# Delta-rule products on four array quarters, turns as products, own outputs centred, HGRN2's past as one sum

**Profiler page.** The page is one execution under the profiler, slowest core; times in us unless marked ns, Lnnn a source line. Parts: engine busy times, 40 slices in busy tenths (PEclk is TensorE's granted clock), DMA queues, the critical chain, the costliest instruction groups (busy, mean ns, idle before and its releaser), DMA issues.

```text
span 561.8 us, 11671 instructions; the slowest of 8 cores (537.1 to 561.8 us)
## 1 busy us (share of the span) xinstructions
PE 507.0 (90%) x4932; PEld 408.8 (73%) x4932; DVE 238.3 (42%) x493; ACT 197.0 (35%) x383; POOL 59.7 (11%) x61
## 2 busy tenths in 40 slices
PE   4699979988999999878799999998699899998995
PEld 2698767866988766667688886867578699848952
DVE  3664262756423522583532322373554665301112
ACT  6652242672323005576222210524416113302112
POOL 1404440400300302200000201100000000000000
PEclk9989998999999999996799999999688888887887
DMA  8670120300200020250010110204973330096000
GB/s 237 204 221 22 55 93 19 88 26 1 54 28 2 24 92 21 56 149 1 4 38 2 27 54 1 76 1 129 327 267 103 111 104 12 24 315 260 2 0 37
DMA packets 13238, 46.19 MB, mean 82 GB/s; under 512 B 1601, under 2 KB 1793, under 8 KB 11650
## 3 DMA queue, kind: packets, MB, share of 16 engines
q1 hardware_dynamic: 12898, 44.40, 25.4%
q0 software_dynamic: 288, 1.05, 0.7%
HBM read 44.92 MB, written 0.52 MB: 81 GB/s over the span
## 4 chain that ended last, share of the span: by engine, by line
PE 71%; DVE 10%; ACT 8%; DMA 4%; issue 4%; POOL 1%; SPq 0%; DVEq 0%; ACTq 0%; POOLq 0%
PE bank L835 9%; PE units L845 8%; PE bank L812 7%; PE bank L832 6%; PE bank L814 5%; PE bank L813 5%; PE bank L845 5%; DMA wraw<-in_w_tiles 3%; PE bank L1179 3%; PE bank L1236 3%; PE bank L1145 3%; ACT B L1266 2%; ACT A L1266 2%; PE units L932 2%; DVE B L1851 1%
## 5 line engine op out<-in xcount | busy, mean ns | idle before, releaser
L812 PE MATMUL bank<-act_hi,whi 128*128 128x512 f32 x176 | 78.6, 446 | 3.0 <-ACT raw L1308 3.0
L814 PE MATMUL bank<-act_hi,wlo 128*128 128x512 f32 x176 | 70.5, 401 | 0.0
L813 PE MATMUL bank<-act_lo,whi 128*128 128x512 f32 x176 | 70.3, 400 | 0.0
L739 POOL TENSOR_SCALAR whi<-wraw 128x512 fp32r<-128x512 f32 x26 | 20.9, 805 | 292.1 <-PE bank L814 250.9
L835 PE MATMUL bank<-h_own,loose 128*128 128x128 f32 (+1 forms) x288 | 45.3, 296 | 6.8 <-issue 6.8
L845 PEld LDWEIGHTS units<-A 64*64 64x64 f32 x1440 | 44.6, 135 | 7.5 <-issue 5.2
L845 PE MATMUL units<-A 64*64 64x64 f32 x1440 | 48.6, 220 | 0.0
L1266 ACT ACTIVATE A<-A 128x64 f32<-128x64 f32 (+3 forms) x62 | 32.3, 521 | 40.6 <-DVE A L1543 11.4
L835 PEld LDWEIGHTS bank<-h_own,loose 128*128 128x128 f32 x288 | 37.7, 193 | 11.0 <-issue 9.0
L812 PEld LDWEIGHTS bank<-act_hi,whi 128*128 128x128 f32 x176 | 33.7, 192 | 15.1 <-issue 3.6
L814 PEld LDWEIGHTS bank<-act_hi,wlo 128*128 128x128 f32 x176 | 33.8, 192 | 8.1
(11 more groups left out here) (242 smaller groups left out, 745.4 us busy)
## 6 DMA issues: line engine op xcount, KB each, us to landing
loose<-in_w_tiles SPq DMA_DIRECT2D x34, 512.0 KB, 4.2
wraw<-in_w_tiles SPq DMA_DIRECT2D x26, 256.0 KB, 2.8
A<-in_x SPq DMA_DIRECT2D x8, 512.0 KB, 9.4
w_out_sb<-in_w_out SPq DMA_DIRECT2D x4, 1024.0 KB, 13.5
wq_sb<-in_wq SPq DMA_DIRECT2D x4, 1024.0 KB, 11.7
wo_sb<-in_wo SPq DMA_DIRECT2D x4, 1024.0 KB, 20.5
rows<-in_mem POOLq DMA_DIRECT2D x1, 512.0 KB, 5.2
hxT<-in_mem POOLq DMA_DIRECT2D x1, 512.0 KB, 7.0
```

What stands on the lines that cost most here:

```text
L739: done(pool, nc.gpsimd.tensor_scalar(hi, wraw[:, q], 1.0, 1.0, ALU.mult, ALU.mult), "w_hi")
L812: mm(bank, wh, act_hi[:, k, cols], start=k == 0, stop=False)
L813: mm(bank, wh, act_lo[:, k, cols], start=False, stop=False)
L814: ins = mm(bank, wl, act_hi[:, k, cols], start=False, stop=k == KT - 1)
```

**Starting point.**

- Median of 3 runs: 562.96 us (561.01 to 590.51)
- Profiled execution, span of its slowest core: 561.8 us
- Spans of the 8 cores in it: 537.1 to 561.8 us
- Granted TensorE clock, mean of a core: 0.912 to 0.970
- TensorE busy with matmuls: 507.0 us (90%)
- VectorE, ScalarE, GpSimd busy: 238.3, 197.0, 59.7 us
- Chain that ended last: TensorE 71%, VectorE 10%, ScalarE 8%, DMA 4%, issue 4%

**Computes.**

```python
def rwkv7_mixer(...):                       # 4 heads of 64
    ...
    def step(S, inp):
        r_t, w_t, k_t, v_t, a_t, b_t = inp
        sa = jnp.einsum('bhij,bhj->bhi', S, a_t)
        S = S * w_t[:, :, None, :] + sa[..., None] * b_t[:, :, None, :] + v_t[..., None] * k_t[:, :, None, :]
        y = jnp.einsum('bhij,bhj->bhi', S, r_t)
        return S, y
    _, y = lax.scan(step, S0, xs)
    y = layer_norm_f32(y, ln_g, ln_b, RWKV_LN_EPS)       # over the 64 channels of a head
    bonus = jnp.sum(r * k * r_k, axis=-1, keepdims=True) * v
    return (y + bonus) * silu(gate)

def hgrn2_mixer(...):                       # chunks of 64 tokens
    def chunk_step(S, inp):
        q_c, k_c, v_c, b_c = inp            # b_c: cumulative sum of log f in the chunk
        o_inter = jnp.einsum('bhtk,bhkv->bhtv', q_c * jnp.exp(b_c), S)
        ...
        S = jnp.exp(b_last)[..., None] * S + jnp.einsum('bhsk,bhsv->bhkv', k_c * jnp.exp(b_last - b_c), v_c)
        return S, o_inter + o_intra
```

**Change tried.**

- A new helper `quarters` opens both banks of a stage and issues the products of both halves of the chunks in turn. The product of a head on rows 0 to 63 or 64 to 127 goes to the same or the other half of the columns, so that four neighbours use four quarters of the array. For the second half of the chunks the heads therefore stand crossed in PSUM; later operands are laid out accordingly.
- `flip` is now made of 64x64 products with the identity (320 in all, for 80 turns of 128x128), each bank copied out by one instruction, the first by ScalarE and the second by VectorE.
- The values are no longer centred in `tok` (which used a matrix `centre` for the turn); the output is centred after `yy` by one product `yc` over the core's own 128 tokens.
- HGRN2 forms its past state as one sum over the first 896 tokens, decayed by a backward scan, and one product for the next chunk, where it had a product and a VectorE step for each chunk.
- `MERGE` and the order of the projection tiles are new; the per-half stages are now one stage for both halves.

```diff
-        halves(rec, ("low", i), lambda h: [("rwb", i)])
-        halves(rec, ("flip", i, 0), lambda h: [("low", i, h)])
+        step(rec, ("low", i))
+        step(rec, ("flip", i, 0))
         for l in range(1, 6):
-            halves(rec, ("invp", i, l), lambda h: [("invt", i, l - 1, h) if l > 1 else ("flip", i, 0, h)])
-            halves(rec, ("invt", i, l), lambda h: [("invp", i, l, h), ("flip", i, l - 1, h)])
+            rec.append((("invp", i, l), [("invt", i, l - 1)] if l > 1 else [("flip", i, 0)]))
+            rec.append((("invt", i, l), [("invp", i, l), ("flip", i, l - 1)]))
             if l < 5:
-                halves(rec, ("flip", i, l), lambda h: [("invt", i, l, h)])
-        halves(rec, ("mk3", "ak", i), lambda h: [("invt", i, 5, h)])
+                rec.append((("flip", i, l), [("invt", i, l)]))
+        step(rec, ("mk3", "ak", i))
         for w in ("rb", "rk"):
-            rec.append((("mk3", w, i, 1), [("invt", i, 5, 1)]))
-        halves(rec, ("tok", "a", i), lambda h: [("mk3", "rb", i, 1), ("mk3", "ak", i, h)])
-        halves(rec, ("xk", i), lambda h: [("mk3", "rk", i, 1)])
-        halves(rec, ("w2", i), lambda h: [("tok", "a", i, h)])
-        halves(rec, ("w1", i), lambda h: [("xk", i, h)])
-        halves(rec, ("hh", i), lambda h: [("w1", i, h)])
-        halves(rec, ("gt", i), lambda h: [("w2", i, h), ("hh", i, h)])
-        rec.append((("qq", i), [("w2", i, 1)]))
+            rec.append((("mk3", w, i), [("invt", i, 5)]))
+        halves(rec, ("tok", "a", i), lambda h: [("mk3", "rb", i), ("mk3", "ak", i)])
+        rec.append((("xk", i), [("mk3", "rk", i)]))
+        rec.append((("w2", i), [("tok", "a", i, 0), ("tok", "a", i, 1)]))
+        rec.append((("w1", i), [("xk", i)]))
+        rec.append((("hh", i), [("w1", i)]))
+        rec.append((("gt", i), [("w2", i), ("hh", i)]))
+        rec.append((("qq", i), [("w2", i)]))
         for c in range(1, NC - 1):
             step(rec, ("cs", i, c))
         step(rec, ("yy", i))
+        step(rec, ("yc", i))
...
-        def turned(bank, dst, hd, odd):
-
-            to, of = slice(hd * HD, hd * HD + HD), slice(odd * CH, odd * CH + CH)
+        def turned(bank, dst, row, odd, crossed=0):
+
+            to, of, e = halves_of(row), halves_of(odd), row ^ crossed
             return (dst[to, :].rearrange("p (c o d) -> p c o d", o=2, d=HD)[:, :, odd, :],
-                    bank[of, :].rearrange("p (c e d) -> p c e d", e=2, d=HD)[:, :, hd, :])
-
-        def flipped(bank, h, l, hd, odd):
+                    bank[of, :].rearrange("p (c e d) -> p c e d", e=2, d=HD)[:, :, e, :])
+
+        def flipped(bank, h, l):
 
             if l == 0:
-                return turned(bank, A[:, rTT, hs(h)], hd, odd)
-            part = lambda ap: ap.rearrange("p c (b s w) -> p c b s w", s=2, w=1 << l)[:, :, :, 0, :]
-            return tuple(part(ap) for ap in turned(bank, A[:, rT, hs(h)], hd, odd))
+                return A[:, rTT, hs(h)], bank
+            part = lambda ap: ap.rearrange("p (b s w) -> p b s w", s=2, w=1 << l)[:, :, 0, :]
+            return part(A[:, rT, hs(h)]), part(bank)
...
-            def pairs(bank, h, lhsT, rhs, post, more=(), chunks=range(8)):
-                for c in chunks:
+            def quarters(name, args, *terms):
+
+                banks = [rw.pe_open(pe, (name,) + args + (h,)) for h in range(2)]
+                for c in range(8):
+                    for h in range(2):
+                        col = slice((8 * h + c) * CH, (8 * h + c + 1) * CH)
+                        for hd in range(2):
+                            for n, (a, b) in enumerate(terms):
+                                ins = mm(banks[h][heads[hd ^ h], c * CH:(c + 1) * CH], A[heads[hd], a, col],
+                                         ident[heads[hd], heads[hd]] if b is None else A[heads[hd], b, col],
+                                         start=n == 0, stop=n == len(terms) - 1)
+                        if c == 7:
+                            rw.pe_post(ins, (name,) + args + (h,))
+
+            def own_chunks(key, *terms):
+
+                bank = rw.pe_open(pe, key)
+                for c in (6, 7):
+                    col = slice((8 + c) * CH, (9 + c) * CH)
                     for hd in range(2):
-                        r, col = slice(hd * HD, hd * HD + HD), slice((8 * h + c) * CH, (8 * h + c + 1) * CH)
-                        terms = [(lhsT, rhs), *more]
                         for n, (a, b) in enumerate(terms):
-                            ins = mm(bank[r, c * CH:(c + 1) * CH], a(r, col), b(r, col), start=n == 0,
-                                     stop=n == len(terms) - 1)
-                post(ins)
+                            ins = mm(bank[heads[1 - hd], c * CH:(c + 1) * CH], A[heads[hd], a, col], A[heads[hd], b, col],
+                                     start=n == 0, stop=n == len(terms) - 1)
+                rw.pe_post(ins, key)
...
-                if kind == "v":
-
-                    for c in range(4 * h, 4 * h + 4):
-                        ins = mm(bank[:, (c - 4 * h) * P:(c - 4 * h + 1) * P], src[:, c * P:(c + 1) * P], centre[:, :],
-                                 start=True, stop=True)
-                    post(ins)
-                    return
                 for c in range(4 * h, 4 * h + 4):
                     ins = tr(bank[:, (c - 4 * h) * P:(c - 4 * h + 1) * P], src[:, c * P:(c + 1) * P], ident)
                 post(ins)
 
-            def low(p, h):
+            def low(p):
                 pe.wait_ge(sem("bars_ready"), p + 1)
-                bank, post = unit(rw, ("L", p, h))
-                pairs(bank, h, of(rkk), of(ra), post)
-
-            def flip(p, l, h):
-
-                if l:
-                    rw.wait_read(pe, ("dTT", p, l, h))
+                quarters("L", (p,), (rkk, ra))
+
+            def flip(p, l):
+
+                for h in range(2):
+                    rw.wait_read(pe, ("dTT", p, l, h) if l else ("L", p, h))
+                quarters("flip", (p, l), (rTT if l else rT, None))
+
+            def invp(p, l):
+
+                for h in range(2):
+                    rw.wait_read(pe, ("flip", p, 0, h) if l == 1 else ("dTT", p, l - 1, h))
+                quarters("P1", (p, l), (rL, rTT))
+
+            def invt(p, l):
+                for h in range(2):
+                    rw.wait_read(pe, ("P1", p, l, h))
+                    rw.wait_read(pe, ("flip", p, l - 1, h))
+                quarters("dTT", (p, l), (rT, rP1))
+
+            def mk3(w, p):
+                if w == "ak":
+                    quarters("ak", (p,), (rk[p], rkk))
                 else:
-                    rw.wait_read(pe, ("L", p, h))
-                bank, post = unit(rw, ("flip", p, l, h))
-                src = A[:, rTT if l else rT, hs(h)]
-                for c in range(4):
-                    ins = tr(bank[:, c * P:(c + 1) * P], src[:, c * P:(c + 1) * P], ident)
-                post(ins)
-
-            def invp(p, l, h):
-
-                rw.wait_read(pe, ("flip", p, 0, h) if l == 1 else ("dTT", p, l - 1, h))
-                bank, post = unit(rw, ("P1", p, l, h))
-                pairs(bank, h, of(rL), of(rTT), post)
-
-            def invt(p, l, h):
-                rw.wait_read(pe, ("P1", p, l, h))
-                rw.wait_read(pe, ("flip", p, l - 1, h))
-                bank, post = unit(rw, ("dTT", p, l, h))
-                pairs(bank, h, of(rT), of(rP1), post)
-
...
+                    own_chunks((w, p, 1), (ra, rr[p]) if w == "rb" else (rk[p], rr[p]))
+
+            def xk(p):
+
+                for h in range(2):
+                    rw.wait_read(pe, ("ak", p, h))
+                    rw.wait_read(pe, ("tok", "v", p, h))
+                quarters("xk", (p,), (rMak, rVt))
+
+            def w2(p):
+
+                for h in range(2):
+                    rw.wait_read(pe, ("tok", "a", p, h))
+                    rw.wait_read(pe, ("dTT", p, 5, h))
+                quarters("w2", (p,), (rTT, rKKt))
+
+            def w1(p):
+
+                for h in range(2):
+                    rw.wait_read(pe, ("xk", p, h))
+                    rw.wait_read(pe, ("dTT", p, 5, h))
+                quarters("w1", (p,), (rTT, rX[p]))
+
+            def hh(p):
+
+                for h in range(2):
+                    rw.wait_read(pe, ("tok", "b", p, h))
+                    rw.wait_read(pe, ("tok", "k", p, h))
+                    rw.wait_read(pe, ("w1", p, h))
+                quarters("hh", (p,), (rKt, rVt), (rBt, rW1))
+
+            def gt(p):
+
+                for h in range(2):
+                    rw.wait_read(pe, ("w2", p, h))
+                quarters("gt", (p,), (rW2, rBt))
 
             def qq(p):
 
                 rw.wait_read(pe, ("w2", p, 1))
                 rw.wait_read(pe, ("rb", p, 1))
-                bank, post = unit(rw, ("qq", p))
-                pairs(bank, 1, of(rW2), of(rMrb), post, chunks=(6, 7))
+                own_chunks(("qq", p), (rW2, rMrb))
 
             def cs(p, c):
 
@@ -1008,14 +1013,25 @@
```

(201 more changed lines are left out.)

74 lines of the change are left out of this document (14 added, 60 removed), and 25 rows, old and new, of tables (MERGE, TILE_ORDER).

**Forecast.** The prediction took TensorE to bound the kernel where the change acts. Savings of 34 us (products), 4 us (turns) and perhaps 3 us (HGRN2), less centring, were taken as 40, with 30 reaching the end: 532 us, range 518 to 552.

**Effect.** Change in run time: -2.5%.

The kernel after takes 547.45 us (median of 4 runs, 545.13 to 548.04) against 563.12 us (now 4 runs, 561.01 to 590.51): ratio 0.9753, 95% interval 0.9717 to 0.9789. It is 2.5% faster; 5.5% was forecast. The ratio leaves out runs of a slower state, such as that of 590.51 us, so it is not the quotient of the two medians (0.972).

What follows compares the result with a forecast made beforehand.

Steps and rivals of the forecast that it cites:

- TensorE bounds the stages: At 150 to 180 and 300 to 330 us TensorE is busy throughout, so time saved there shortens the span nearly one to one.
- Four quarters halve a product: In the 64x64 products, four array quarters run side by side: about 15 ns each, saving 34 us over 2,300 products.
- The turns save 4 us of TensorE: In the turns, 80 full-size ones (8.8 us) become 320 products taking 5 us, saving 4 us.
- 30 of 40 us reach the end: Over the whole kernel, 30 us of the 40 us saved shorten the time, giving 532 us.
- Exposed copies behind joined stages: Both halves of a level end together, leaving copies exposed: roughly 0.5 us on each of some 20 steps, partly covered by projections.
- HGRN2 gives 3 us, centring costs 1.5 in each pair: HGRN2's shorter past sum gives back perhaps 3 us; centring the own outputs adds about 1.5 us of chain per pair.

**Why the direction was right and the size was not.**

The main cause of the measured gain is the overlap of four array quarters. On one chip the kernel after took 546.1 us, and the same kernel with its products issued half by half (two quarters at a time) 563.2. So the overlap brings 17 us. Everything else in the change (new order, joined stages, short copies of the turns, centring, HGRN2's one sum) brings little in sum, as long as the overlap is off: on another chip that kernel stood at 0.9998 of the kernel before (0.9969 to 1.0027). Cores with alike clocks put the rest at 2 to 4 us in favour of the change on cores with the higher clock (538.9 for 541.0 us on one chip, 537.5 for 541.6 on the other), and at 1 us against it on the rest.

- **TensorE bounds the stages (right for the kernel before).** It was busy for all of two windows of 30 us there, and for 84.6 us of the 88.3 of pair 0's product stage.
- **Four quarters halve a product (right).** A run of 64 records went from 2.01 to 1.16 us, 15 ns from start to start by an estimate that takes off the 0.22 us that a record lasts. On one chip TensorE spent 57.8 us instead of 87.3 on products and turns with the overlap.
- **The turns save 4 us of TensorE (mis-sized).** The forecast counted 320 products with the identity as 320 instructions of 15 ns. An fp32 matmul is recorded as two, so they are 640; a turn stage takes 1.16 us where 8 full-size turns took 1.04. Ten such stages are 11.6 us by estimate, for 12.65 us that the turns took before: at most 1 us. In all, products and turns fell by 34.9 us, not 38.
- **30 of 40 us reach the end (the step that failed).** The forecast took TensorE's time to shorten the span nearly one to one, less 10 us. (Its stated terms, 34, 4 and 3 less 3 for centring, make 38, not 40.) On one chip, 29.6 us of TensorE's time for products and turns were worth 17.1 us. The rest came back as waits of TensorE in the two product stages themselves: on two cores of that chip with alike clocks, its busy time there was 31.2 us shorter with the overlap and its idle time 13.6 us longer, 24.4 for 10.8. VectorE's and ScalarE's work in these stages stayed as long (60.4 and 45.7 us for 60.9 and 45.6), and the stretch between the pairs took 51.1 us in both. The forecast had named such waits behind joined stages, at some 10 us; it put nothing down for the clock.
- **The clock, which the forecast left out.** It costs time in these kernels; how much of the quarters' loss it is was not shown. With half of each product left out of the kernel before, in its old order, TensorE's 33.4 us gave about 22: the clock of the first product stage fell from 1.00 to 0.92, and the other matmuls of the two stages took 6.2 us more, while idle time grew by 5.3. With 23 us of matmuls that nothing reads, put into the waits of the kernel after, it took 538.75 instead of 546.1 us, and by cores with alike clocks 5 to 8 us less. But these held the clock at 0.97 to 1.00 from 165 to 270 us, above the 0.89 to 0.95 with quarters off and the 0.90 to 0.95 before, so part of this gain was open to those kernels too. The Trainium skill, page "TensorE: Matmul & The Clock Gate", section "Loop structure matters more than you think", says that the loop nest decides whether matmuls stay at the full clock, and shows a long wait (there for a DMA) between matmuls as the bad case. These traces agree on the waits: over the eight cores the clock from 165 to 270 us was 0.84 to 0.93, and 0.97 to 1.00 with the waits filled. The order of the real matmuls was the same in both.
- **288 projection matmul records that took 9.3 us more than before.** They took 55.0 us after and 45.7 before on the slowest cores, and 54.1 with quarters off. So most of the rise came with the new order of the stages, not with the quarters.
- **Exposed copies behind joined stages (named, and small).** With ScalarE's copies in the levels of the inverse cut from 377 to 187 ns, and VectorE's alike, cores with a mean clock of 0.94 or more had a median of 521.8 us, the same as with full copies on another chip. No gain is seen at the end.
- **HGRN2 gives 3 us, centring costs 1.5 in each pair (not shown either way).** They were not run alone. They belong to the remainder that sums to little, and the remainder's error is as large as these terms.
- **A rival that fell: the order of the opening.** The first product started 13 us earlier after the change, almost the whole gain. That order put alone into the kernel before moved the first product to 110 to 112 us, and the time by nothing (0.9985, 0.9944 to 1.0026): the next stage took 94 to 102 us for 88 to 92.

What stays open: which waits make up the 13.6 us (the joined stages, the fixed order, the ring of three banks and copies outside the inverse's levels are left), and how much of the loss on the slowest cores is the clock's. No run took the joined stages apart, and none changed the order of the projections around them.

**What to carry to other kernels.**

Before a saving on the busiest engine is counted at the end, ask how much of the same stretch it will then spend waiting for the others: here 30 us of matmul time were worth 17, and 14 came back as idle time in the same stages. Ask as well whether waits let TensorE's clock fall, and test that with matmuls that nothing reads, sized to the wait and no longer: 23 us of them gained 7.4 us, 46 us of them lost 4. Compare cores whose clocks are alike, or a chip's clock is taken for the change's. A milestone that comes earlier in the trace is no gain until the end has moved.

**What the runs showed of the hardware.**

- All four 64x64 quarters work at once in fp32: 64 records in 1.16 us for 2.01, and over the whole kernel 2,944 records in 57.8 us against 87.3 with two at a time.
- An fp32 matmul appears as two matmul records: 183 added matmuls of 128x128 gave 366 records and 46 us, about 0.13 us for a record and 0.25 us for a matmul. A turn of 128x128 appears as one: eight took 1.04 us. That makes full-size turns as cheap as the same turns by quarters, 1.16 us.
- The clock stood at half (0.50) after TensorE had been busy for 3.21 and for 4.27 of 6 us. With matmuls put into the second wait (5.65 us busy) it stayed at 1.00.
- From 400 us on, the granted clock stood at 0.83 to 0.87 on four of a chip's eight cores and at 0.96 to 0.98 on the others, in the kernel before and in the kernel after. The first group took 554.9 to 561.8 us before, the second 537.1 to 542.1.
